# Modulation as row sums, projections by channel quarters with kept partial sums

**Profiler page.** The page is one execution under the profiler, slowest core; times in us unless marked ns, Lnnn a source line. Parts: engine busy times, 40 slices in busy tenths (PEclk is TensorE's granted clock), DMA queues, the critical chain, the costliest instruction groups (busy, mean ns, idle before and its releaser), DMA issues.

```text
span 1005.7 us, 10323 instructions; the slowest of 8 cores (994.9 to 1005.7 us)
## 1 busy us (share of the span) xinstructions
PE 852.3 (85%) x3902; PEld 676.1 (67%) x3902; DVE 791.2 (79%) x969; ACT 491.4 (49%) x589; POOL 41.4 (4%) x64
## 2 busy tenths in 40 slices
PE   0197697799989788898889799998999999999994
PEld 0176576697877678855567577776777777776773
DVE  3777777778776788869669888889888888887886
ACT  0223223523344433222156767675777776666663
POOL 1000000040000110000000000004000000000001
PEclk9996897899998899989779999999999999999998
DMA  8999999999997998878689979997999999999992
GB/s 273 345 332 305 345 338 312 329 308 328 335 324 273 313 333 298 266 274 273 208 272 319 307 245 341 341 334 255 321 337 341 340 329 339 339 337 333 335 335 106
DMA packets 44482, 309.68 MB, mean 308 GB/s; under 512 B 5648, under 2 KB 5776, under 8 KB 7440
## 3 DMA queue, kind: packets, MB, share of 16 engines
q1 hardware_dynamic: 41616, 298.87, 88.8%
q0 software_dynamic: 2240, 10.00, 3.1%
q10 hardware_dynamic: 576, 0.15, 0.1%
HBM read 306.61 MB, written 2.39 MB: 307 GB/s over the span
## 4 chain that ended last, share of the span: by engine, by line
DMA 43%; DVE 24%; PE 22%; ACT 8%; issue 3%; SPq 0%; DVEq 0%
DMA raw<-in_wstream 43%; DVE wlo L704 11%; DVE acc L723 8%; ACT whi L530 5%; PE banks L930 5%; PE banks L932 5%; PE banks L931 5%; PE banks L1114 1%; PE banks L1090 1%; PE banks L1089 1%; PE banks L1149 1%; PE banks L1203 1%; ACT xg L567 1%; ACT hx L570 1%; DVE mx L742 0%
## 5 line engine op out<-in xcount | busy, mean ns | idle before, releaser
L530 ACT ACTIVATE whi<-raw 128x1024 fp32r<-128x1024 f32 x370 | 377.6, 1056 | 354.7 <-DMA raw<-in_wstream 317.7
L704 DVE TENSOR_TENSOR wlo<-raw,whi 128x1024 fp32r<-128x1024 f32 x370 | 445.9, 1244 | 108.3 <-ACT whi L530 104.4
L723 DVE SCALAR_TENSOR_TENSOR acc<-raw,conds,acc 128x512 f32<-128x512 f32 x348 | 237.8, 748 | 28.7 <-DMA raw<-in_wstream 28.6
L930 PE MATMUL banks<-whi,h2h 128*128 128x512 f32 x352 | 146.0, 415 | 8.7 <-DVE wlo L704 7.2
L932 PE MATMUL banks<-whi,h2l 128*128 128x512 f32 x352 | 140.4, 399 | 0.0
L931 PE MATMUL banks<-wlo,h2h 128*128 128x512 f32 x352 | 139.9, 397 | 0.0
L930 PE MATMUL banks<-whi,hx 128*128 128x512 f32 x176 | 75.5, 429 | 31.0 <-DVE hx L815 20.1
L930 PEld LDWEIGHTS banks<-whi,h2h 128*128 128x128 f32 x352 | 66.7, 190 | 30.6 <-DVE wlo L704 11.9
L930 PE MATMUL banks<-whi,fh 128*128 128x512 f32 x176 | 71.8, 408 | 8.5 <-DVE wlo L704 8.2
L931 PEld LDWEIGHTS banks<-wlo,h2h 128*128 128x128 f32 x352 | 66.9, 190 | 17.4 <-issue 2.4
L932 PEld LDWEIGHTS banks<-whi,h2l 128*128 128x128 f32 x352 | 66.7, 190 | 16.2
(11 more groups left out here) (188 smaller groups left out, 1051.3 us busy)
## 6 DMA issues: line engine op xcount, KB each, us to landing
raw<-in_wstream SPq DMA_DIRECT2D x284, 1024.0 KB, 8.8
xg<-in_xkeys POOLq DMA_DIRECT2D x4, 1024.0 KB, 13.0
rpbr<-in_rpb POOLq DMA_DIRECT2D x8, 144.0 KB, 7.2
xs<-in_xown POOLq DMA_DIRECT2D x1, 1024.0 KB, 11.0
out_y<-xs SPq DMA_DIRECT2D x4, 256.0 KB, 2.2
ropek<-in_rope_keys POOLq DMA_DIRECT2D x1, 512.0 KB, 12.7
V<-in_vc POOLq DMA_DIRECT2D x1, 512.0 KB, 18.2
KTt<-in_kcT POOLq DMA_DIRECT2D x1, 512.0 KB, 9.7
```

Of the source, the lines that this page charges most:

```text
L530: A(whi[:, m % HALVES, :], raw[:, n % SLOTS, x * 1024:(x + 1) * 1024], ACT.Copy).then_inc(hi_ready, 1)
L704: W.tensor_tensor(wlo[:, m % HALVES, :], raw[:, n % SLOTS, x * 1024:(x + 1) * 1024], whi[:, m % HALVES, :].bitcast(f32), ALU.subtract).the ...
L723: ins = W.scalar_tensor_tensor(out=a, in0=w, scalar=c, in1=a, op0=ALU.mult, op1=ALU.add)
L930: mm(out, ah, bh, start=first, stop=False)
```

**Old kernel.**

| | before |
|---|---|
| median of 3 runs | 1038.8 us (1003.92 to 1055.26) |
| the profiled execution, its own time | 1007.52 us |
| its span on the slowest core (core 2) | 1005.7 us |
| busy: TensorE / VectorE / ScalarE / GpSimd | 852.3 / 791.2 / 491.4 / 41.4 us |
| read from HBM by this core | 306.61 MB |
| DMA: mean rate over the span | 308 GB/s |
| granted TensorE clock, mean of the core | 0.934 |

**Computes.**

```python
mod = silu(cond) @ w_mod + b_mod              # w_mod 2048 x 12288 -> sh1, sc1, g1, sh2, sc2, g2
h   = x * (1 + sc1) + sh1
z   = h @ w_in                                # na q,k,v 3 x 1024 | q_lat 512 | kv_lat 512 | k_rope 64
q   = rmsnorm(q_lat) @ w_q_b;  c_kv = rmsnorm(kv_lat)
o_a = neighbourhood_attention(q, k, v, cached k, v, relative bias)      # 8 heads x 128
o_b = latent_attention(q, c_kv @ w_kv_b, rotary parts, cached c_kv)     # 8 heads, keys 512 + 128
x   = layernorm(ALPHA * x + g1 * (concat(o_a, o_b) @ w_o))
h2  = x * (1 + sc2) + sh2
out = layernorm(ALPHA * x + g2 * ((silu(h2 @ w_gate) * (h2 @ w_up)) @ w_down))   # d_ff 5632
```

**Change tried.** The modulation weights are stored transposed: output columns on the partitions, all 2048 inputs along a row. A chunk is one VectorE instruction that multiplies by `condb` (the SiLU of the conditioning row, spread on all partitions by TensorE at the start) and sums each row into one column of `msum`; the folds and TensorE's three chunks are gone. The eight projection halves form two sets of four. Each group of channels runs through both sets, and between them the partial sums are copied out of PSUM (ScalarE) or added to what was kept (VectorE). `kr` comes with one half the bytes and two products in place of three. In the attention the mask row rides in the rotary product, the key products go over 512 and 128 keys instead of two times 320, the probabilities are scaled by ScalarE and turned with the identity instead of a diagonal matrix, and outputs have two PSUM banks. The bias is made by VectorE instead of GpSimd. Rows that are spread over the partitions are made from a transposed column and a loaded pick matrix. The last four modulation chunks are placed about the first layer norm. The stream's chunks lie in memory with a row pitch of 2176 floats instead of 2048. The diff, cut to its core (`accum_out` is the row's sum):

```diff
+LATE_MODS = 4
+ROW_PITCH = 2048 + 128
...
+SETS = (("k", 0), ("k", 1), ("q", 1), ("v", 1)), (("kv", 0), ("v", 0), ("ql", 0), ("q", 0))
+SEGMENTS = ((0, 0), (1, 2), (3, 3)), ((0, 1), (2, 3))
+MODS_AFTER = (2, 1, 0, 0, 2, 2, 0, 1), (3, 2, 0, 0, 1, 1, 0, 1), (2, 1, 0, 0, 2, 2, 0, 1)
+SAVED_WITH = {"k": "main", "kv": "main", "v": "v", "q": "q", "ql": "l"}
+
+
+def quad_chunks(g):
+    first = 0 if g in (0, 2) else 1
+    todo = [("w", name, half, g) for which in (first, 1 - first) for name, half in SETS[which]]
+    if g == 3:
...
+
+def set_of(name, half):
...
     take(8)
-    for g in range(4):
-        take(1)
-        S += [("modcol", g), ("w", "kv", 0, g), ("h", g), ("w", "v", 0, g)]
-        take(4)
-        S += [("w", "ql", 0, g)]
-        take(3 if g < 3 else 2)
-
-    w = lambda name, half, *cs: [("w", name, half, c) for c in cs]
-    S += w("kr", 0, 0) + [("kvnorm",)]
-    rest = [("v_evac", 0)]
-    rest += w("k", 0, 0) + [("qlnorm",)] + [("kr_swap",)] + w("k", 0, 1) + [("kr_rope",)] + w("k", 0, 2, 3)
-    rest += w("v", 1, 0, 1) + [("k_evac", 0)] + w("v", 1, 2, 3) + w("k", 1, 0, 1) + [("v_evac", 1)] + w("k", 1, 2, 3)
-    rest += w("q", 0, 0, 1) + [("k_evac", 1)] + w("q", 0, 2) + [("turn_ql",)] + w("q", 0, 3) + [("turn_ckv",)]
...
-    rest += [("q_rope",), ("raw", "qn", 1), ("turn_qr",)] + w("vm", 0, 0) + [("qn_evac",), ("qr_evac",)]
+    S += [("modcol", 0), ("h", 0, 0)]
+    for g in range(3):
+        todo = quad_chunks(g)
+        for n, (s, mods_after) in enumerate(zip(todo, MODS_AFTER[g])):
+            S.append(s)
+            if n == 0:
+                S.append(("h", g, 1))
+            S.extend(evictions(g, todo, n))
+            take(mods_after)
+        S += [("modcol", g + 1), ("h", g + 1, 0)]
...
-    take(len(mods))
+    take(len(mods) - LATE_MODS)
...
+    S += [("turn_h",), ("w", "gu", 0, 0), ("wo_evac", 3)]
+    take(1)
+    S += [("ln1",), ("h2", 0), ("h2", 1), ("w", "gu", 0, 1)]
+    take(1)
+    S += [("h2", 2), ("h2", 3)]
+    take(1)
+    S += [("w", "gu", 0, 2)]
+    take(1)
+    S += [("modcol", NGROUPS - 1)]
...
-PE_MODS = [("mod", g, 6) for g in range(1, 4)]
-SUMS = {s: n for n, s in enumerate(s for s in STREAM if s[0] == "mod" and s not in PE_MODS)}
-RAWS = {s: n for n, s in enumerate(s for s in STREAM if s[0] == "raw" or s in PE_MODS)}
+SUMS = {s: n for n, s in enumerate(s for s in STREAM if s[0] == "mod")}
...
                     act.wait_ge(x_in[g % 2], 16 * (g // 2 + 1))
                     act.wait_ge(modcol_ready, g + 1)
...
+                    which, n = s[1:]
+                    if which == "main" and n == 1:
+                        for b in (0, 2):
+                            act.wait_ge(w_used, used_after("k", b // 2, 0))
+                            A(kpart[:, 2 * b:2 * b + 4, :].rearrange("p h c -> p (h c)"), bank_pair(b), ACT.Copy).then_inc(main_saved, 1)
+                    elif which == "main" and n == 2:
+                        act.wait_ge(w_used, used_after("kv", 0, 1))
+                        for b in (0, 2):
+                            A(kvn[:, b:b + 2, :].rearrange("p t c -> p (t c)"), bank_pair(b), ACT.Copy).then_inc(main_saved, 1)
...
+                elif s[0] == "soft":
+                    m = s[1]
+                    act.wait_ge(inv_ready, m + 1)
+                    A(probs(m), probs(m), ACT.Copy, scale=rs[:, m % 2, 1:2]).then_inc(prob_ready, 1)
...
 
-            def gemv(s):
+            def row_sum(s):
 
                 g, i = s[1:]
-                n, m = AT[s], 4 * SUMS[s]
+                n, w = AT[s], raw[:, AT[s] % SLOTS, :]
                 dve.wait_ge(loaded[n % SLOTS], 16 * (n // SLOTS + 1))
-                if i == 0 and g >= 2:
-
-                    dve.wait_ge(folded, g - 1)
-                for x in range(4):
-                    cols = slice(x % 2 * 512, (x % 2 + 1) * 512)
-                    w, a, c = raw[:, n % SLOTS, x * 512:(x + 1) * 512], acc[:, g % 2, cols], conds[:, 2 * i + x // 2:2 * i + x // 2 + 1]
-                    if i == 0 and x < 2:
-                        ins = W.tensor_scalar(a, w, c, None, ALU.mult)
-                    else:
-
-                        dve.wait_ge(mod_acc, m + x - 1)
-                        ins = W.scalar_tensor_tensor(out=a, in0=w, scalar=c, in1=a, op0=ALU.mult, op1=ALU.add)
-                    ins.then_inc(mod_acc, 1)
+                W.scalar_tensor_tensor(out=w, in0=w, scalar=1.0, in1=condb[:, :], op0=ALU.mult, op1=ALU.mult,
+                                       accum_out=msum[:, 8 * g + i:8 * g + i + 1]).then_inc(mod_summed, 1)
 
...
                 if m >= 2:
 
-                    dve.wait_ge(pt_done, m - 1)
-                own.link(W.reciprocal(rs[:, m % 2, 1:2], rs[:, m % 2, 0:1]))
-                W.tensor_scalar(diag2[:, m % 2, :], idt[:, :], rs[:, m % 2, 1:2], None, ALU.mult).then_inc(diag_ready, 1)
...
+                    if which == "main" and n == 3:
+                        for b in (0, 2):
+                            dve.wait_ge(w_used, used_after("k", b // 2, 2))
+                            part = kpart[:, 2 * b:2 * b + 4, :].rearrange("p h c -> p (h c)")
+                            W.tensor_tensor(part, bank_pair(b), part, ALU.add).then_inc(main_saved, 1)
+                    elif which == "main" and n == 4:
+                        dve.wait_ge(w_used, used_after("kv", 0, 3))
+                        for b in (0, 2):
+                            part = kvn[:, b:b + 2, :].rearrange("p t c -> p (t c)")
+                            W.tensor_tensor(part, bank_pair(b), part, ALU.add).then_inc(main_saved, 1)
+                    elif which == "main" and n == 5:
+                        for half in range(2):
+                            dve.wait_ge(w_used, used_after("kr", 0, 0))
+                            W.tensor_tensor(KTt[:, 4 * half:4 * half + 4, 0:2 * P],
+                                            bank_pair(2 * half).rearrange("p (h c) -> p h c", c=2 * P),
+                                            kpart[:, 4 * half:4 * half + 4, :], ALU.add).then_inc(main_saved, 1)
+                    elif which == "v" and n >= 3:
+                        half = n % 2
...
+                elif s[0] == "rowcols":
+                    r = s[1]
                     dve.wait_ge(modcol_ready, NGROUPS if r >= 3 else 6)
-                    if n == 0:
-
-                        dve.wait_ge(scores_done, NH)
-                    elif n >= 2:
-
-                        dve.wait_ge(row_done, n - 1)
-                    W.tensor_tensor((diag if r else diag0)[:, n % 2, :].rearrange("p (k t) -> p k t", k=8),
-                                    idt[:, :].unsqueeze(1).to_broadcast([P, 8, P]),
-                                    ROW_COLS[r][:, 8 * half:8 * half + 8].unsqueeze(2).to_broadcast([P, 8, P]),
-                                    ALU.mult).then_inc(row_diag, 1)
+                    if r:
+
+                        dve.wait_ge(row_turned, r)
+                    cols = ROW_COLS[r]
...
+                            pe.wait_ge(krc_in, 48)
                             pe.wait_ge(kr_ready, 1)
-                        r = slice(h % 2 * ROPE, (h % 2 + 1) * ROPE)
-                        for x in range(2):
-                            keys = slice(x * HALF_KEYS, (x + 1) * HALF_KEYS)
-                            out = ps[b + x][:, 0:HALF_KEYS]
-                            mm(out, onesr[0:1, :], mrowr[0:1, keys], start=True, stop=False)
-                            mm(out, qnT[:, h, :], (knB if h >= 4 else knA)[:, h % 4, keys], start=False, stop=False)
-                            ins = mm(out, qrT[r, h // 2, :], krT[r, keys], start=False, stop=True)
+                        for keys in (slice(0, 512), slice(512, ML_KEYS)):
+                            out = pair(b)[:, keys]
+                            mm(out, qnT[:, h, :], (knB if h >= 4 else knA)[:, h % 4, keys], start=True, stop=False)
+                            ins = mm(out, qrT[:, h, :], krT[:, keys], start=False, stop=True)
                     ins.then_inc(scores_done, 1)
                 if 1 <= n <= 2 * NH:
 
                     m = n - 1
...
                     for k in range(keys_of(m) // P):
-                        ins = mm(pt_psum(m)[:, k * P:(k + 1) * P], probs(m)[:, k * P:(k + 1) * P], diag2[:, m % 2, :],
-                                 start=True, stop=True)
+                        ins = turn(pt_psum(m)[:, k * P:(k + 1) * P], probs(m)[:, k * P:(k + 1) * P], idt[:, :])
                     ins.then_inc(pt_done, 1)
...
-                elif s in PE_MODS:
-
...
-                    for j in range(8):
-                        for x in range(2):
-                            ins = mm(ps[6][:, j:j + 1], raw[:, n % SLOTS, x * 1024 + j * P:x * 1024 + (j + 1) * P],
-                                     conds[:, 2 * i + x:2 * i + x + 1], start=j + x == 0, stop=False)
-                    ins.then_inc(raw_used, 1)
...
-                    begun = ("mod", g, 6) in PE_MODS
-                    for j in range(8):
```

(97 more changed lines are left out.)

457 lines of the change are left out of this document (257 added, 200 removed).

**Effect.** The edit saved 4.1% of the run time.

The changed kernel takes 964.14 us (median of 4 runs, 963.41 to 966.07). The ratio to the kernel before is 0.9588, with a 95% interval of 0.9547 to 0.9629. Ratios compare undisturbed runs alone (here 1003.92 and 1007.89 us before), and a gain in us is reckoned from the ratio, while a time given by itself is the median of all runs. So some 42 us are gone. The forecast was 980 us, 26 us less.

What follows compares the result with a forecast made beforehand. The prediction took the weight stream as the bound, held up between 300 and 600 us with about 44 us missing. A little over half returns, some 26 us: 1006 less 26 is 980 us, 8 chances in 10 for 952 to 1012 us.

Steps and rivals of the forecast that it cites:

- What bounds the kernel: the stream, held up between 300 and 600 us.: Whole kernel: bound by its weight stream over most of its span, held to 302, 258 and 284 GB/s from 300 to 600 us.
- A bit over half of the 44 us missing there comes back, 26 us.: 300 to 600 us: 14.6 MB missing against an estimated 330 GB/s, about 44 us; some 26 us expected back.
- One pass of 2.2 us in place of 3.0 us: Modulation on VectorE: one pass per chunk replaces four instructions, saving some 68 us, about 30 in the held-up stretch.
- The folds cost 30.9 us of TensorE and 48.6 us of waiting before them.: TensorE: loses 192 folding products, 30.9 us, and the 48.6 us it stood before them for VectorE.
- Mask products and waits in the heads go too.: Heads, TensorE: mask products and waits go as well; no size given.
- The four late modulation chunks fill the gap in the stream at the first norm.: First norm: the four late chunks fill the gap in the stream; no size given.
- Outside 300 to 600 us nearly nothing can be won.: Rest of the span: stream nearly full, 325 GB/s at 200 to 300 us, 324 at 700 to 800 us; little to win.
- Some twenty additions of sums kept between the sets cost 25 us of VectorE: Projections on VectorE: some twenty additions of about 1.24 us each, 25 us, mostly before 300 us where VectorE is 74% busy.
- The strongest way to a slower kernel: Between the sets: TensorE waits about 3 us at each of ten hand-overs, the heads win nothing, 1036 us; slower by over 2%: 0.08.
- The new row pitch gets nothing.: Stream's memory layout: the new pitch changes neither bytes nor, by any row, the rate; given nothing.

**Why the gain came, and why it was larger than forecast.**

The measured change is a ratio of 0.9588 (0.9547 to 0.9629), 964.1 us where before took 1003.9 and 1007.9 us. The forecast was 980 us within 952 to 1012 us, so the time lay within the range, but the gain was 42 us and not 26.

**The main cause is that the folds are gone.** In a fold TensorE summed VectorE's accumulator over the partitions, once in 8 modulation chunks, in order with the products of the heads. With these folds left out of the old kernel, and VectorE's four multiply-adds a chunk kept, the ratio was 0.976 (0.973 to 0.979), 24.8 us of 1031.7. The whole row-sum modulation put into the old kernel gave 0.9756 (0.971 to 0.980), 24.9 us of 1020.0: no more, within some 5 us. With the folds kept in place but cut to one product each it was 0.989 (0.986 to 0.992), 11 us. So about half of it, between 30 and 67% by the intervals, was TensorE's time in them, and the rest is put down to their place in the queue, which no run took away alone: a fold waits for the last multiply-add of its group, the scores of the next head wait behind the fold, and VectorE waits for the scores before it frees the stream's next buffer. In the trace of before the fold at 474.37 us took 3.57 us, and 10.6 us of scores, turns and output products followed on the chain. The two runs on the folds alone were made on a chip with a granted clock of 0.85, where the others had 0.93, so TensorE's share may be smaller elsewhere; but on a chip at 0.93 the row sums in four pieces, which put back two thirds of VectorE's time and no fold, had a ratio of 0.9757, as in one piece. That the folds count the same in the new order of the changed kernel is taken over from the old one and was not tried.

**Point by point.**

- *What bounds the kernel: the stream, held up between 300 and 600 us.* Right. The windows of 100 us from 300 us went from 302, 258 and 284 GB/s to 324, 329 and 315.
- *A bit over half of the 44 us missing there comes back, 26 us.* Mis-sized, and the largest part of the error. Between chunks 90 and 160 of the 284, which pass in that stretch, the changed kernel's lead grew by 38 us, from -4 to 34.
- *One pass of 2.2 us in place of 3.0 us frees 68 us of VectorE, some 30 us of it where it counts.* The pass took 2.29 us, as estimated, but both steps from there failed. First the saving: instructions of 748 ns overlap, and four of them kept VectorE busy 2.66 us a chunk and not 3.0 (247.3 us for 93 chunks, 219.2 us now for 96). So 28 us were freed in all, and about 15 us, by the same figures, in the 39 chunks of the heads. Then its worth: the old kernel without folds and with the four multiply-adds won as much as with one pass. Between 318 and 499 us VectorE stood 26.8 us waiting for TensorE's scores and 2.0 us for the stream; without folds it waited 13.4 us for scores between 325 and 485 us. Its own busy time was not what held the stage.
- *The folds cost 30.9 us of TensorE and 48.6 us of waiting before them.* The right item for the wrong number: the longest of those waits is 41.7 us, at the start of the kernel, before TensorE's first product. With the row sums and no folds TensorE still stood idle there, for 41.1 us. In the heads, from 318 to 499 us, only 2.9 us of idle time ended with a fold. What a fold costs is seen in the chain of waits of the head stage and not in the idle time before it.
- *Mask products and waits in the heads go too.* Right in direction, without a price of its own. With the old products put back the changed kernel took 979.6 us, beside 973.6 and 973.8 us on the same chip with the rows made in the old way and with the old row pitch, which cost nothing: 6 us. Against the changed kernel itself, whose ratio was 0.9596 in another lot, those 6 us don't stand out.
- *The four late modulation chunks fill the gap in the stream at the first norm.* This failed. The four chunks that pass there took 21.2 us to be issued, and 21.5 us before, where four chunks elsewhere in that part take mostly 12 to 13 us. From 520 to 540 us the changed kernel still shows a DMA share of 0.68, where 0.81 and 0.83 stood before from 560 to 600 us.
- *Outside 300 to 600 us nearly nothing can be won.* This failed too. The feed-forward part, with a window from 700 to 800 us at 324 GB/s and a DMA share of 0.96, was read as full; about 7 us came from there, between chunks 180 and 200. In the old kernel GpSimd made the residual input x1 in two passes of 4.85 and 5.40 us, and two of VectorE's splits lasted 4.9 and 5.6 us instead of 1.22 while they ran; from 691 to 705 us the stream fell to 204 GB/s. From 705 to 800 us it ran at 335 GB/s, so the stall made the window look slow. The changed kernel makes x1 on VectorE, which neither the description of the change nor the forecast names. With x1 alone put back on GpSimd the 80 chunks from 160 on took 259 us, against 252 for the changed kernel beside it, and the stretched splits were back. The Trainium skill, SBUF — State Buffer, section "SBUF: two separate sides", says that VectorE with two SBUF inputs and a GpSimd operation that reads SBUF take one pair of ports in turn, each for a whole instruction. The trace agrees: GpSimd's passes ended at 694.89 and 700.37 us, and the two long splits each 1.1 us later, which is about the time of a split alone. What lies between 335 GB/s and the 341 GB/s of the changed kernel stays open.
- *Some twenty additions of sums kept between the sets cost 25 us of VectorE, where it has room.* Too dear, and harmless as forecast: there are thirteen, of 13.5 us together, and at chunk 90 the changed kernel is 4 us late, and no more. The strongest way to a slower kernel, TensorE waiting 3 us at each of ten hand-overs, did not come about: between 60 and 300 us TensorE waited 3.2 and 0.8 us for a kept sum.
- *The new row pitch gets nothing.* Right. With a pitch of 2048 the ratio was 0.9547 (0.952 to 0.957) and the feed-forward windows showed 335 and 336 GB/s; with 2176 they showed 337 and 336 in another lot. The picked rows brought nothing either: 0.9544 with the old way.

The sum from the runs, if the parts simply add up: 25 us for the folds, about 6 for the head products, 7 for x1, together 38. Some 4 us of the 42 are left; the four late modulation chunks, the bias on VectorE, the order of the projections and VectorE's work after the last product were not tried apart. That 980 us came as near as it did is in part luck: VectorE's saving was put too high, the folds were priced by a wait that costs nothing, and x1 was not in the sum.

**What to carry to other kernels.**

Where a stage passes work back and forth between two engines, a small product that one of them must do in between, and that waits for the other, costs more than its own time; look for it in the chain of waits and in the order of the queue, since the total of idle time before it can come from a place where nothing waits. The busy time of a group, and not the mean of one times the count, tells what an engine spends on it: here 2.66 us and not 3.0 for four multiply-adds. A window with a DMA share of 0.96 can hide a stall of some us: look in it for single instructions that are much longer than the median of their group. An engine with little to do, as GpSimd here, isn't a free place for work when its passes stretch those of the engine that frees the buffers.

**What the runs showed of the hardware that was not expected.**

- GpSimd's passes over 128x2048 in SBUF held up VectorE's 128x1024 splits until they ended, on all 8 cores: on the slowest 4.9 and 5.6 us instead of 1.22, about 8 us of VectorE for 10.3 us of GpSimd. In the changed kernel the longest split of all 368 took 1.228 us.
- In the head stage of the old kernel the same pair of score products took 1.37 us between 478 and 484 us and 0.74 us at 491 us, at a mean granted clock of 0.62 from 470 to 487 us and 0.93 from 487 to 499 us. The sixteen pieces of a fold took 3.57 us in the first stretch and 1.68 us at 414 us: about the ratio of the 1.2 and 2.4 GHz levels. The clock falls without folds too: the changed kernel has 0.75 and 0.57 from 440 to 480 us, with TensorE busy 12.94 and 7.72 of each 20 us, and its stream runs on at 342 and 354 GB/s:

```profile
440.00:460.00 20.00, 12.94 (x63) 11.30 (x63) 17.12 (x23) 6.21 (x13) 0.52 (x1) 0.75 1.01 342
460.00:480.00 20.00, 7.72 (x24) 6.10 (x25) 13.18 (x15) 6.18 (x7) 0.00 (x0) 0.57 1.01 354
```

- The same kernel moved at 341 GB/s on one chip and 337 on another in the full stretch, and the kernel before took 1004 to 1008 us in the comparison and 1020, 1021 and 1032 us on the chips of the three lots, the last at a granted clock of 0.85 instead of 0.93. Rates of two kernels are worth comparing only on the same chip: the step from 324 to 341 GB/s looked like an effect of the row pitch, but without it the changed kernel ran at 335 and 336 GB/s, where it ran at 337 and 336 with it on the next chip.
